# Splitting the exponential from the logarithm and root of a linear recurrence on ScalarE, and spreading out the position adds

**Trace summary.** How to read it: one execution, slowest core, us unless ns; L and a number is a source line. 1 busy time by engine, 2 the same in 40 slices (tenths; PEclk the granted TensorE clock), 3 DMA queues, 4 the chain that set the end, 5 groups by cost and what they waited for, 6 DMA issues and landing times.

```text
span 3836.0 us, 54892 instructions; the slowest of 8 cores (3795.7 to 3836.0 us)
## 1 busy us (share of the span) xinstructions
PE 3679.6 (96%) x17769; PEld 1688.5 (44%) x17769; DVE 2037.0 (53%) x3131; ACT 1871.7 (49%) x2891; POOL 629.4 (16%) x649
## 2 busy tenths in 40 slices
PE   5999997899999999999999999999999999999999
PEld 2444433344344444444444444444444444444445
DVE  5443775676575666653644544544544454544532
ACT  4224664666565666654642535435263453535431
POOL 1221142211232122110011011110111111011010
PEclk9999998999999999999999999999999999999999
DMA  9978868656688667769565645555554555646543
GB/s 308 315 239 222 197 169 185 175 189 169 215 257 259 214 202 229 231 194 211 130 201 195 223 161 218 172 193 191 193 208 157 190 192 184 217 158 224 173 158 131
DMA packets 130790, 772.06 MB, mean 201 GB/s; under 512 B 15728, under 2 KB 18960, under 8 KB 69776
## 3 DMA queue, kind: packets, MB, share of 16 engines
q1 hardware_dynamic: 90560, 629.84, 48.8%
q0 software_dynamic: 22672, 107.25, 12.4%
q10 hardware_dynamic: 17280, 31.46, 2.7%
HBM read 683.27 MB, written 141.58 MB: 215 GB/s over the span
## 4 chain that ended last, share of the span: by engine, by line
PE 86%; DMA 5%; DVE 4%; ACT 2%; issue 2%; POOL 1%; SPq 0%; DVEq 0%; ACTq 0%; POOLq 0%
PE PS L424 34%; PE PS L376 29%; PE PS L463 18%; PE PS L563 3%; DMA WR<-s_wd 1%; PE PS L472 1%; DMA STG<-w_mod 1%; ACT L816 1%; DMA s_gu<-WR 1%; DMA WR<-w_gu 1%; DMA XG<-xin 0%; DMA WR<-w_wg 0%; PE PS L535 0%; PE PS L441 0%; DVE ZBB L1308 0%
## 5 line engine op out<-in xcount | busy, mean ns | idle before, releaser
L424 PE MATMUL PS<-XM,WR 128*128 128x512 bf16 x5248 | 1169.4, 381 | 12.5 <-DMA WR<-w_gu 4.3
L424 PEld LDWEIGHTS PS<-XM,WR 128*128 128x128 bf16 x5248 | 514.6, 98 | 639.7 <-issue 29.8
L463 PE MATMUL PS<-H,WR 128*128 128x512 bf16 x3344 | 740.4, 383 | 31.0 <-DMA WR<-s_wd 26.1
L816 ACT ACTIVATE TMP<-PS 128x512 f32<-128x512 f32 x640 | 377.7, 597 | 762.2 <-PE PS L424 388.4
L1299 DVE TENSOR_TENSOR H<-TMP,PS 128x512 bf16<-128x512 f32 x440 | 298.5, 685 | 683.4 <-PE PS L424 386.2
L376 PE MATMUL PS<-HM,WR 128*128 128x512 bf16 x2304 | 533.0, 380 | 5.4 <-DVE MXC L1308 3.6
L463 PEld LDWEIGHTS PS<-H,WR 128*128 128x128 bf16 x3344 | 329.0, 99 | 434.2 <-issue 47.1
L1954 POOL TENSOR_TENSOR RS<-RS,SQT 128x512 f32<-128x512 f32 x228 | 320.7, 1407 | 1200.7 <-ACT SQT L816 1149.1
L1308 DVE SCALAR_TENSOR_TENSOR XG<-PS,GH,XG 128x512 f32<-128x512 f32 (+1 forms) x232 | 168.4, 731 | 330.9 <-PE PS L463 231.3
L816 ACT ACT_TABLE_LOAD x226 | 290.0, 1283 | 109.4 <-PE PS L376 39.3
L376 PEld LDWEIGHTS PS<-HM,WR 128*128 128x128 bf16 x2304 | 223.6, 98 | 268.4 <-issue 9.6
(11 more groups left out here) (217 smaller groups left out, 3762.9 us busy)
## 6 DMA issues: line engine op xcount, KB each, us to landing
WR<-s_gu SPq DMA_DIRECT2D x176, 1024.0 KB, 6.8
WR<-s_wd SPq DMA_DIRECT2D x128, 704.0 KB, 4.5
WR<-s_f SPq DMA_DIRECT2D x68, 1024.0 KB, 5.1
STQ<-w_gu SPq DMA_DIRECT2D x22, 1024.0 KB, 14.4
XG<-XA SPq DMA_DIRECT2D x10, 2048.0 KB, 10.0
WR<-s_wv SPq DMA_DIRECT2D x18, 1024.0 KB, 5.1
WR<-s_wu SPq DMA_DIRECT2D x18, 1024.0 KB, 6.2
yout<-XG SPq DMA_DIRECT2D x9, 2048.0 KB, 11.5
```

The source lines that it names most:

```text
L424: ins = e.matmul(b, lhsT=v[:, a, kc, jj * 128:(jj + 1) * 128], rhs=xm[:, kc, :], start=kc == 0, stop=kc == 7)
L463: ins = e.matmul(b, lhsT=p[:, j * 128:(j + 1) * 128], rhs=h[:, j, :], start=j == 0, stop=j == NJ - 1)
L816: e.activation(out=out, in_=in_, func=func, **kw).then_inc(*ac.did(*key))
```

**Old kernel.**

- median of 3 executions: 3834.11 us (3833.52 to 3837.68)
- the profiled execution: 3837.59 us, span 3836.0 us on its slowest core
- spans of its eight cores: 3795.7 to 3836.0 us
- TensorE, VectorE, ScalarE, GpSimd busy: 96%, 53%, 49%, 16%
- share of the chain that ended last: PE 86%, DMA 5%, DVE 4%, ACT 2%, issue 2%, POOL 1%
- TensorE busy, granted clock in 576 to 672 us: 72.63 of 96 us, 0.86
- the same in 672 to 768 us: 84.50 of 96 us, 0.96
- the same in 768 to 864 us: 88.95 of 96 us, 0.95
- the same in 1344 to 1440 us: 96.00 of 96 us, 1.00

**Computes.**

```python
def swiglu(x, w_gate, w_up, w_down):
    return (jax.nn.silu(x @ w_gate) * (x @ w_up)) @ w_down

def rg_lru(x, h0, w_r, b_r, w_i, b_i, lam, reverse):
    ...
    r = jax.nn.sigmoid(jnp.einsum('bthi,hij->bthj', xh, w_r).reshape(B, T, D_RNN) + b_r)
    i = jax.nn.sigmoid(jnp.einsum('bthi,hij->bthj', xh, w_i).reshape(B, T, D_RNN) + b_i)
    log_a = (LRU_C * r.astype(jnp.float32)) * jax.nn.log_sigmoid(lam.astype(jnp.float32))
    a = jnp.exp(log_a)
    mult = jnp.sqrt(jnp.maximum(-jnp.expm1(2.0 * log_a), 0.0))
    bx = mult * (i * x).astype(jnp.float32)
    a_cum, b_cum = lax.associative_scan(_lru_combine, (a, bx), reverse=reverse, axis=1)
    ...

xs = x_sample + grid_pos_embed(x_sample.shape[1], x_sample.dtype)[None]
for l in range(DEPTH):
    xs, _, _ = trunk_layer(xs, c, state_rnn_fwd[:, l], state_rnn_bwd[:, l], layer_params(l))
```

**Patch.**

`ex` is split in two. `exa` is the exponential of the gates, `exb` the logarithm and the second exponential. In the 90 steps and in the FFN of tiles 3 to 7, `exa` is issued at the start of the step that had `ex`, ahead of that step's squares, casts and SiLU, and `exb` where `ex` stood; VectorE's `bb` moves from behind that step's FFN product to the start of the step. In the merge stage `exa` stays where `ex` was, at the end of its step, and `exb` goes into the next step, behind its convolution and gate work and ahead of its activations; GpSimd's product that needs it moves one step with it. The backward recurrence keeps `ex`. Separately, the position adds of tiles 1 to 3 are spread from two per step over four steps (from step 9 for tile 1, step 11 for tiles 2 and 3) to one per step from step 13; the squares and their sums start at step 14 in place of 12, and two weight casts of GpSimd move from steps 18 and 20 to 21 and 22.

```diff
+            def exa(*jobs):
                 for j in jobs:
...
                     act(th[:, 0:W], th[:, 0:W], AF.Exp, ("ea", *j), bias=L4[:, 8 * d + c:8 * d + c + 1], scale=L4[:, 8 * d + c:8 * d + c + 1])
+
+            def exb(*jobs):
                 for j in jobs:
                     W, b = width(j[0], j[2]), jb("BB", *j)[0]
                     q.wait_ge(*ve.by("bb", *j))
...
@@ scalar, 90 steps @@
+                if z in ZEX:
+                    exa((*ZEX[z], 0), (*ZEX[z], 1))
                 if s == 0:
...
-                if 12 <= s < 20:
-                    sq(1, t + 1, s - 12, xf(t + 1), ("po", "pos", t + 1, 0, s - 12))
+                if 14 <= s < 22:
+                    sq(1, t + 1, s - 14, xf(t + 1), ("po", "pos", t + 1, 0, s - 14))
...
                 if z in ZEX:
-                    ex((*ZEX[z], 0), (*ZEX[z], 1))
+                    exb((*ZEX[z], 0), (*ZEX[z], 1))
@@ scalar, merge stage (and the same in its last 16 steps) @@
                 mconv(s)
+                mexb(s - 1)
                 if s < 8:
...
-                mex(s)
+                mexa(s)
@@ scalar, tiles 3 to 7 @@
                 for s in range(30):
+                    if s in FEX:
+                        exa(*((p, c, 0) for c in FEX[s]))
...
                     if s in FEX:
-                        ex(*((p, c, 0) for c in FEX[s]))
+                        exb(*((p, c, 0) for c in FEX[s]))
@@ vector, 90 steps (tiles 3 to 7 alike) @@
+                if z in ZEX:
+                    bb(*ZEX[z], 0)
+                    bb(*ZEX[z], 1)
                 if s == 0:
...
                     down(1, t, s - NJ, xf(t))
-                if z in ZEX:
-                    bb(*ZEX[z], 0)
-                    bb(*ZEX[z], 1)
@@ gpsimd, 90 steps @@
-                if (9 if t == 0 else 11) <= s < (13 if t == 0 else 15):
-                    for m in range(8):
-                        if m // 2 == s - (9 if t == 0 else 11):
-                            pos(t + 1, 0, m, xf(t + 1), "x", t + 1)
-                if 12 <= s < 20:
-                    ad(1, t + 1, s - 12)
+                if 13 <= s < 21:
+                    pos(t + 1, 0, s - 13, xf(t + 1), "x", t + 1)
+                if 14 <= s < 22:
+                    ad(1, t + 1, s - 14)
...
-                if s in ((10, 12) if t == 0 else (18, 20)):
-                    cast("mod", 10 + 2 * t + (s in (12, 20)))
+                if s in ((10, 12) if t == 0 else (21, 22)):
+                    cast("mod", 10 + 2 * t + (s in (12, 22)))
@@ gpsimd, merge stage @@
-                if s in MEX:
-                    for u in MEX[s]:
+                if s - 1 in MEX:
+                    for u in MEX[s - 1]:
                         mbx(*u)
```

More of the change, by code:

```diff
@@ L897, in ex @@
             def ex(*jobs):
+                exa(*jobs)
+                exb(*jobs)
+            def exa(*jobs):
                 for j in jobs:
@@ L1081, in mconv, with mexa, mexb @@
                     gate(*MGA[s], 0)
-            def mex(s):
+            def mexa(s):
                 if s in MEX:
-                    ex(*((*u, 0) for u in MEX[s]))
+                    exa(*((*u, 0) for u in MEX[s]))
+            def mexb(s):
+                if s in MEX:
+                    exb(*((*u, 0) for u in MEX[s]))
             for s in range(34):
@@ L1101, in scalar @@
                     merge(L, 9, f)
-                mex(s)
+                mexa(s)
             for s in range(16):
                 mconv(34 + s)
-                mex(34 + s)
+                mexb(33 + s)
+                mexa(34 + s)
                 if s > 0:
@@ L1761, in vector @@
                 for s in range(30):
+                    if s in FEX:
+                        for c in FEX[s]:
+                            bb(p, c, 0)
                     if s == 0:
@@ L1783, in vector @@
                         down(1, t, s - NJ, xf(t), *([("po", "pos", 3, 1, s - NJ)] if t == 3 else []))
-                    if s in FEX:
-                        for c in FEX[s]:
-                            bb(p, c, 0)
                     if s in FGA:
@@ L2074, in gpsimd @@
                     rp(8 + s % 2, s // 2)
[L2075 to L2078, removed]
                 if s == 17:
@@ L2083, in gpsimd @@
                 mback(s)
+                if s in (20, 22, 24, 26):
+                    cast("f2", (s - 20) // 2)
+                if s in (28, 30):
+                    cast("wo", (s - 28) // 2)
             for s in range(16):
```

**Effect.** The kernel needs nearly the same time, 0.36% less.

The ratio of the time after to the time before is 0.9964, 95% interval 0.9952 to 0.9976: 3834 us times 0.0036 is 14 us less, where the forecast was 15. The medians of six executions each are 3825.02 and 3836.28 us; a few disturbed executions, with one die or both at a lower clock, are among them, and the ratios and means of this document leave such executions out. The profiled execution took 3824.73 us.

A forecast was written before the change was run, and what follows sets the result against it. TensorE was taken to bound the kernel; of 27.3 us of its waits 20.7 would go and about 5 return, leaving 15 us gained: 3819 us, range 3806 to 3834.

The forecast's parts named there:

- TensorE bounds the kernel: Whole kernel: TensorE is the limiting engine, though not quite full in the 90 steps and the merge stage.
- ScalarE's cast ahead of the gate matmuls: 90 steps and merge stage: what TensorE lacks from ScalarE, 20.2 us in six waits and 7.1 us in one.
- ScalarE's waits for the product in the 90 steps: Within exponential blocks, ScalarE's 30.3 us in 15 waits for VectorE's product would be taken out by the change.
- the added table loads: 90 steps and tiles 3 to 7: two more loads of 1.28 us per affected step, some 26 us either stretch, none reaching TensorE.
- tiles 3 to 7 would win nothing: First FFN of tiles 3 to 7: TensorE busy 96.00 of 96 us, so the split has nothing to win.
- the transfers of the down weights: Largest gap in 576 to 672 us; claimed to stay.
- the 8.7 us of the position part: Step 12 of tile 2: TensorE's worst wait, 8.73 us, behind a square whose position add waits for input; taken as gone.
- 4 us of the 7.1: Merge stage: 4 us of TensorE's 7.1 us wait for the cast were taken as gone.
- The term for the 90 steps: 90 steps: some 8 of the other 11.5 us of TensorE's waits for the cast were taken as gone.
- term for new waits: About 5 us come back, from the sum of squares one step ahead of its use and SiLU starting later.

**Why the prediction was right, and which terms of its sum were not.**

**The main cause.** The kernel is faster because ScalarE no longer stands between the first exponential and the logarithm of a recurrence block until VectorE has made the product in between. It does other work in that time, and so the casts and biases that TensorE waits for come sooner. (In the 90 steps VectorE's product moves ahead with it; the two moves were not tried apart there. In the merge stage VectorE's order is unchanged.) With the block split in the merge stage alone the kernel took 0.9971 of its time (0.9959 to 0.9983), and that stage went from 164.6 to 157.2 us in the mean, alike on all cores; with it split in the 90 steps alone the mean core span (the mean of the eight cores' spans) fell by 9.6 us, give or take 6, and TensorE's waits for the cast from 18.5 to 10.0 us. The other part of the change, the position adds, does not help: alone it left the slowest core where it was (1.0001, 0.9989 to 1.0013) and made the mean core span 6.6 us longer. With all three splits and the position part undone the kernel took 0.9951 (0.9937 to 0.9965) and the mean core span was 18.4 us shorter. The parts sum to 9.6 + 7.8 - 6.6 = 10.8 us, and the whole change brought 12.0 us in the two profiles' means; with margins of several us on both, that agreement is no proof.

**What was right.** That TensorE bounds the kernel, and that ScalarE's cast ahead of the gate matmuls was a large part of what it lacked in these stages: those waits fell from 18.5 to 9.1 us in the 90 steps (means over the cores). That ScalarE's waits for the product in the 90 steps would shrink, though only half went: 30.3 us ahead of the logarithm became 3.7, and 5.1 us ahead of its table load became 14.0. That the added table loads would hardly reach TensorE: of 41 more of 1283 ns, 52.6 us of ScalarE, about half stand in tiles 3 to 7, and that stage took 600.3 us before and 599.1 us with all three splits and the position part undone. That tiles 3 to 7 would win nothing: 600.3 us before, 602.6 after, within the scatter of the cores. That the transfers of the down weights would stay: 12.5 and 14.8 us.

The Trainium skill, page "ScalarE: Activation LUTs", section "What ACT_TABLE_LOAD costs", gives about 1283 ns for the load and about 1380 ns more for a drain at every switch, 2.66 us in all. The trace agrees on the load and not on the drain: with the merge stage alone split, an activation ended at 941.05 us, the load began at 941.07 and the next activation at 942.36. By the page's sum the 41 added switches would be an estimated 109 us of ScalarE; the loads took 52.6 us more, and the idle time ahead of all of them went from 109.4 us (226 loads) to 111.4 us (267 loads).

**The step that failed: the 8.7 us of the position part.** The prediction took TensorE's longest wait, the one behind the position add in step 12 of tile 2, as gone through the later squares, and booked it as the largest term of the sum. That wait did go: with both parts none is above 4.1 us on any core. But the same part brought new waits. With the position part alone TensorE waited 4.8 us less for the cast (18.5 to 13.7) and 8.3 us more for the FFN product of VectorE (3.5 to 11.8). On top of all three splits it took nothing off the first (7.8 without it, 9.1 with it) and added 2.9 to the second (5.8 to 8.7). The cause is GpSimd: one position add and one sum per step, each ready as the one before ends, ran as a chain of seven instructions, and a scan of VectorE that takes 0.69 us took 8.76 us beside it. With the squares and sums two steps later but the adds left where they were, the scans were back at 2.46 us at most, the waits for the product at 4.3 us, and those for the cast at 10.4: at the waits the gain that the prediction saw can be had, and the spreading of the adds spoils it. Whether it shows in the time is open (the mean core span was 4.0 us shorter in one execution, within the scatter of the kernel before).

**The merge stage was mis-sized.** It was booked at 4 us of the 7.1 that stood at the one wait for the cast there. That wait fell by only 1.4 us, to 5.7; what is left is behind another wait, of ScalarE's table load for a product of the gMLP (4.67 us before, 3.69 us after). But the stage gained 7.3 us, since the waits for the banks of the convolution, 5.6 us in three, which the sum left out, went too (0.5 to 1.0 us are left with the merge stage alone split). With only GpSimd's order changed the stage stayed at 164.6 us, so the gain is ScalarE's.

**The term for the 90 steps and the term for new waits.** The small waits for the cast were booked at 8 of 11.5 us; with the 90 steps split alone all waits for the cast together shrank by 8.5, and with the whole change by 9.4. About 5 us were expected back as new waits, from the sum of squares one step ahead of its use and from the later SiLU. They came, 5.2 us, but at the FFN product: 2.4 us with the split of the 90 steps and 2.8 more with the rest, both behind VectorE instructions that took longer beside instructions of GpSimd. With what was measured the sum reads 9.4 + 7.3 - 5.2 = 11.5 us, beside 12.0 in the mean core span; the forecast's was 16.7 + 4 - 5 = 15.7, written as 15. That the two lie so close is in part luck: the terms for the cast in the 90 steps were 7.3 us too large together and the merge stage's 3.3 us too small, and the size of the new waits was right for another reason than the one given.

**What to carry to other kernels.**

Where an engine alternates with another inside one block (a, then the other's b, then c), put work that needs neither between a and c, and pay the added table loads, as long as that engine is not the one that bounds. Before spreading GpSimd's work evenly, look at what VectorE does beside it: what counts is how long GpSimd runs without a gap and which VectorE instruction falls beside it. Four adds in a row held a product for 5.48 us in the kernel before, and seven instructions in a row, adds and sums interleaved, held a scan for 8.76 us; the position part as a whole made the mean core span 6.6 us longer. Where the whole time scatters by as much as the effect, read a stage's length on all cores: 157.3 against 164.6 us, each within 1.4 us on all cores, was plain in one execution where the whole time needed many.

**What the runs showed of the hardware that was not expected.**

- A VectorE instruction can be kept out for as long as GpSimd runs instructions without a gap: a scan took 8757 ns where 692 are usual, over seven GpSimd instructions in a row, and it ended 0.56 us after the last. In the kernel before it had already happened to a product: 5483 ns where 684 are usual, over four position adds in a row, and it ended 0.55 us after the last (376.14 + 5.48 = 381.62; 376.14 + 4.93 = 381.07). The longest scan was 6.3 us or more on seven of eight cores with the position part alone, 5 us or more on seven of eight with the whole change, and at most 2.46 us on every core of the kernels that kept the adds where they were. The Trainium skill, page "SBUF — State Buffer", section "Who interferes with whom", says that a VectorE instruction with two inputs in SBUF contends with a GpSimd instruction that reads SBUF, and its section "SBUF: two separate sides" that whichever starts first has the shared ports for the whole instruction. The trace agrees that the scan, which has two such inputs, is blocked (8757 ns); but it differs in what follows: the turn did not pass to the scan when the first of the seven ended.
- The rise of 2.4 us at the FFN product that came with the split of the 90 steps alone (3.5 to 5.9 us) is one wait of 2.47 us on core 0, with no long scan beside it: ahead of that product a product, two scans and a copy took 6.75 us beside GpSimd's sums of squares, where they took 4.41 us before. The product `bb` that the split moved is not among them. Whether another order of the sums would take this wait away wasn't tried.
